# A decoder trunk on eight cores: mixer steps reordered, weight casts moved, one down-projection piece split over three chunks

## The diff under test

Twelve things differ. (1) In the first layer the cast jobs are dealt out by `FIRST`: one, one, two, two, four and four for tiles 1 to 6, two after the convolution and three in the first feed-forward tile. (2) For tiles after a layer's first, chunks 0 to 3 of `pre_scale` run on ScalarE, the others on VectorE. (3) VectorE runs the first half of `pre_norm` after the gated products 2 and 3, and `branch_scale` of C after the second half. (4) The statistic of branch C has the bank SF instead of one of the ring's, and that of A the bank SM. (5) At tile 0 of the second layer the `pre` statistic of tile 1 comes after all four blocks of gate projections, and ScalarE's squares for it after the four tanh. (6) At tile 0 GpSimd makes the pool sums ahead of the pair sums. (7) At the layer boundary and at the end VectorE adds the residual. (8) Each part of x is then loaded once its own part is added. (9) The last `fpost` statistic sums four pairs, made by VectorE. (10) Down piece (0, 0), eight matmuls at j = 13, becomes 3, 3 and 2 at j = 12, 13 and 14. (11) Before the first two powers of a layer's feed-forward part GpSimd waits for the convolution's last group. (12) GpSimd's semaphore `g_fx` becomes `x_out`.

```diff
-EARLYJ = {11: (1, 0), 13: (0, 0), 18: (0, 1), 19: (1, 1)}
+EARLYJ = {11: (1, 0, 0, 8), 12: (0, 0, 0, 3), 13: (0, 0, 3, 6), 14: (0, 0, 6, 8), 18: (0, 1, 8, 16), 19: (1, 1, 8, 16)}
...
+def scaled(i, c):
+    l, t = divmod(i, NT)
+    if t > 0 and c < 4:
+        return "act", 4 * (i - l - 1) + c + 1
+    return "dve", 4 * (i + l) + c + 1
...
+FIRST = [0, 0, 1, 2, 4, 6, 10, 14, 14]
...
+    def stat_bank(kind):
+        return SF if kind in ("C", "fpost") else SM
...
-                    if tb == (3 if i == 0 else 1) and t < NT - 1:
+                    if tb == (3 if t == 0 else 1) and t < NT - 1:
                         stat("pre", i + 1)
...
+            def pre_scale(i):
+                l, t = divmod(i, NT)
+                b = x_load(1, l, t)[0]
+                act.wait_ge(v_xr, 2 * i + 1)
+                if i >= 2:
+                    act.wait_ge(*ready(("u", i - 2, 2)))
+                for c in range(4):
+                    act.activation(out=HTM[:, i % 2, c, :], in_=X[:, b, c, :], func=AF.Identity, scale=DV[:, l, c:c + 1],
+                                   bias=MOD[:, l, c:c + 1]).then_inc(a_ht, 1)
...
                     rstd("fpost", i - 1)
-                    if more:
-                        for q in range(4):
-                            pre_square(i + 1, q)
...
-                        if more and i > 0:
+                        if more and t > 0:
                             rstd("pre", i + 1)
                         if t > 0:
                             rstd("C", i - 1)
                             rstd("A", i - 1)
-                if i == 0:
-                    rstd("pre", 1)
+                if t == 0:
+                    if l > 0:
+                        for q in range(4):
+                            pre_square(i + 1, q)
+                    rstd("pre", i + 1)
                 act.wait_ge(v_vs, 2 * i + 2)
                 for c in range(3):
                     act.wait_ge(*ready(("u", i, c)))
                     act.activation(out=UU[:, c, :], in_=out_bank(("u", i, c)), func=AF.Gelu).then_inc(fb[RING[("u", i, c)][0]], 1)
+                if more:
...
+                if more:
+                    pre_scale(i + 1)
...
-                for c in range(8):
+                for c in range(4 if t > 0 else 0, 8):
...
+            def add_f(i, m):
+                b = x_load(2, i // NT, i % NT)[0]
+                v.wait_ge(v_yf, 4 * i + m + 1)
+                v.tensor_tensor(out=YF[:, 2 * m:2 * m + 2, :], in0=X[:, b, 2 * m:2 * m + 2, :], in1=YF[:, 2 * m:2 * m + 2, :], op=ALU.add).then_inc(x_out, 1)
...
                         post_f(i - 1, m)
+                        add_f(i - 1, m)
...
-                if t < NT - 1 and i > 0:
-                    pre_norm(i + 1, 0)
                 gated(l, i, 2)
                 gated(l, i, 3)
+                if 0 < t < NT - 1:
+                    pre_norm(i + 1, 0)
                 if i == 0:
                     pool_weights(l)
                     sgu_bias()
-                    pre_norm(1, 0)
-                if t > 0:
-                    branch_scale(l, i - 1, "C")
+                if t == 0:
+                    pre_norm(i + 1, 0)
                 if t == 0:
                     first_tokens(l, i)
                 if t < NT - 1:
                     pre_norm(i + 1, 1)
+                if t > 0:
+                    branch_scale(l, i - 1, "C")
+                if t < NT - 1:
                     pre_scale(i + 1)
                 if t > 0:
                     branch_scale(l, i - 1, "A")
...
+                if i == L * NT - 1:
+                    for q in range(4):
+                        add_pair("fpost", i, q)
...
-                for job in JOBS[JPT * t:JPT * t + JPT][part::parts]:
+                jobs = JOBS[JPT * t:JPT * t + JPT] if l > 0 else JOBS[FIRST[t]:FIRST[t + 1]]
+                for job in jobs[part::parts]:
...
+            def pool_sums(i):
+                for c in range(2):
+                    g.wait_ge(*freed(("z", i, c)))
+                g.wait_ge(g_halo, i + 1)
+                n = step(g.tensor_tensor(out=PA[:, :, 1:527], in0=ZC[:, :, 1:527], in1=ZC[:, :, 0:526], op=ALU.add))
+                g.wait_ge(g_self, n)
+                g.tensor_tensor(out=PB[:, :, 3:527], in0=PA[:, :, 3:527], in1=PA[:, :, 1:525], op=ALU.add).then_inc(g_pool, 1)
...
-                    cast_jobs(0, t - 1, 0, 2)
-                for c in range(2):
-                    g.wait_ge(*freed(("z", i, c)))
-                g.wait_ge(g_halo, i + 1)
-                n = step(g.tensor_tensor(out=PA[:, :, 1:527], in0=ZC[:, :, 1:527], in1=ZC[:, :, 0:526], op=ALU.add))
-                g.wait_ge(g_self, n)
-                g.tensor_tensor(out=PB[:, :, 3:527], in0=PA[:, :, 3:527], in1=PA[:, :, 1:525], op=ALU.add).then_inc(g_pool, 1)
+                    cast_jobs(0, t, 0, 2)
+                if t > 0:
+                    pool_sums(i)
...
+                    if i == 0 and j in (0, 3, 5):
+                        cast_job(0, JOBS[16 + (0, 3, 5).index(j)])
...
+                g.wait_ge(*ready(("cv", l, NG - 1)))
+                if l == 0:
+                    for job in JOBS[14:16]:
+                        cast_job(0, job)
...
-                        sp.wait_ge(g_fx, 4 * i)
...
+                            sp.wait_ge(x_out, 4 * (i - 1) + h + 1)
+                            x_part(x_load(1, l, 1)[0], src, h)
```

More of the change, by code:

```diff
@@ L61, in sums @@
 def sums(kind, i):
-    return 4 if kind in ("post", "fpre") and i % NT == 0 else SUMS[kind]
+    return 4 if kind in ("post", "fpre") and i % NT == 0 or (kind, i) == ("fpost", L * NT - 1) else SUMS[kind]
 def stat_order():
@@ L87 @@
 ST = {s: n for n, s in enumerate(STATS)}
-SN = [sum(k != "C" for k, _ in STATS[:n]) for n in range(len(STATS))]
 PAIR0, SUM0, SUM_OF_PAIR, STAT_OF_SUM = {}, {}, [], []
@@ L111, in ring_order @@
                 keys += [("ga", i, b, h) for h in range(2)]
-                if b == 2 and t > 0:
-                    keys.append(("st", i - 1))
             keys += [("u", i, c) for c in range(3)]
@@ L124, in ring_order @@
             n += 1
-            if g == 7:
-                out.append((("st", l * NT + NT - 1), n % 6))
-                n += 1
         for t in range(-1, NT):
@@ L349, in build @@
     v_ht = sem("v_ht")
+    a_ht = sem("a_ht")
     v_yts = sem("v_yts")
@@ L378, in build @@
     x_add = sem("x_add")
-    g_fx = sem("g_fx")
+    x_out = sem("x_out")
     def ready(key):
@@ L386, in freed @@
         return fb[b], n + 1
+    def stat_bank(kind):
+        return SF if kind in ("C", "fpost") else SM
     def stat_done(n):
-        kind, i = STATS[n]
-        return ready(("st", i)) if kind == "C" else (p_st, SN[n] + 1)
+        return p_st, n + 1
     def stat_read(n):
-        kind, i = STATS[n]
-        return freed(("st", i)) if kind == "C" else (a_ln, SN[n] + 1)
+        return a_ln, n + 1
     def out_bank(key):
@@ L440, in stat @@
                 n = ST[(kind, i)]
[L441 to L447, removed]
+                out = stat_bank(kind)[:]
+                same = [s for s in range(n) if stat_bank(STATS[s][0]) is stat_bank(kind)]
+                if same:
+                    pe.wait_ge(*stat_read(same[-1]))
                 if kind == "fpost" and i < (L - 1) * NT:
@@ L453, in stat @@
                     mm = pe.matmul(out, lhsT=onesb[:], rhs=BT[:, b, :] if nb == 4 else BS[:, (b0 + b) % 3, :], start=b == 0, stop=b == nb - 1)
-                mm.then_inc(p_ring if kind == "C" else p_st, 1)
+                mm.then_inc(p_st, 1)
             def mod_group(g):
@@ L486, in mixer_in @@
                         if tb == 0:
-                            pe.wait_ge(v_ht, 8 * i + kc + 1)
+                            eng, n = scaled(i, kc)
+                            pe.wait_ge(a_ht if eng == "act" else v_ht, n)
                         mm = pe.matmul(out[:, 0:384], lhsT=HT[:, kc, tb * 128:(tb + 1) * 128], rhs=WV[:, kc, :], start=kc == 0, stop=kc == 7)
@@ L587, in mod_quarter @@
                     i = l * NT + t
-                    last = ("fpost", i - 1) if t > 0 else ("A", i + NT - 1)
+                    last = ("fpost", i - 1) if t > 0 else ("C", i + NT - 1)
                     pe.wait_ge(*stat_read(ST[last]))
@@ L642, in ffn @@
                     if j in EARLYJ:
-                        m, p = EARLYJ[j]
-                        if p == 0:
+                        m, p, k0, k1 = EARLYJ[j]
+                        if k0 == 0:
                             if more:
@@ L648, in ffn @@
                                 pe.wait_ge(a_yf, 8 * (i - 1) + 7 + m)
-                        piece(i, m, p)
+                        piece(i, m, p, k0, k1)
                     if more and j == POSTJ:
@@ L715, in rstd @@
                     act.wait_ge(*rstd_used(*STATS[n - 3]))
[L716 to L721, removed]
+                act.activation(out=SS[:, n % 3, :], in_=stat_bank(kind)[:], func=AF.Ln, scale=1.0 / DIV[kind], bias=EPS).then_inc(a_ln, 1)
                 act.wait_ge(*stat_read(n))
```

(31 more changed lines are left out.)

## The program it belongs to

```python
# D_MODEL 1024, BATCH 8 (one per core), SEQ 4096, DEPTH 2, D_FF 2816
for l in range(DEPTH):
    sh1, sc1, g1, sh2, sc2, g2 = split(silu(c) @ mod_w[l] + mod_b[l], 6)
    h = rms_norm(x, mix_pre_g[l]) * (1.0 + sc1) + sh1
    z_a, z_b, z_c = split(h @ w_in[l], [768, 1536])            # 1792 columns
    y_a = spatial_gating(gelu(z_a), ...)    # u * (masked 128x128 per head @ layer_norm(v) + b)
    y_b = silu(layer_norm(causal_conv31(a * sigmoid(g))))      # a, g = split(z_b)
    y_c = trailing_means_2_4_8_16(z_c) - z_c, through 4 small matmuls
    y = concat(rms_norm(y_a), rms_norm(y_b), rms_norm(y_c)) @ w_out[l]
    x = x + g1 * rms_norm(y, mix_post_g[l])
    h = rms_norm(x, ffn_pre_g[l]) * (1.0 + sc2) + sh2
    ug, uv = split(causal_conv3(h @ ffn_up[l]), 2)
    y = (gelu(ug) * uv) @ ffn_down[l]
    x = x + g2 * rms_norm(y, ffn_post_g[l])
```

## Where the time went without the edit

| | |
|---|---|
| median of the runs, slowest core | 3221.51 us (lowest 3219.6) |
| the profiled execution | 3214.01 us, its span 3212.5 us |
| busy: PE, DVE, ACT, POOL | 2744.9, 2189.6, 1877.0, 1495.9 us |
| second layer's mixer, six stretches of 30 us from 1740 to 1920 us: PE busy | 23.89 to 27.57 us |
| the same: DVE busy | 25.53 to 28.52 us |
| the same: ACT busy | 17.15 to 20.88 us |
| 190 to 220 us (first layer's mixer): PE, DVE, ACT busy; DMA share | 4.58, 0.00, 0.00 of 30 us; 0.99 |
| 100 to 345 us: x loads (512 KB each), median from issue to landing | 40.7 us |
| the last feed-forward tile's end: last down matmul to last add | 3179.42 to 3197.83 us |

### Its profile

How to read it: one execution, slowest core, us unless ns; L and a number is a source line. 1 busy time by engine, 2 the same in 40 slices (tenths; PEclk the granted TensorE clock), 3 DMA queues, 4 the chain that set the end, 5 groups by cost and what they waited for, 6 DMA issues and landing times.

```text
span 3212.5 us, 52724 instructions; the slowest of 8 cores (3184.5 to 3212.5 us)
## 1 busy us (share of the span) xinstructions
PE 2744.9 (85%) x14852; PEld 1319.2 (41%) x14852; DVE 2189.6 (68%) x3701; ACT 1877.0 (58%) x2845; POOL 1495.9 (47%) x1025
## 2 busy tenths in 40 slices
PE   3746874999999999999976888589999999999996
PEld 1423362444444444444433445334444444444432
DVE  2846845768677686866757886376868677687673
ACT  2534624675757667576535663367675766767652
POOL 2523521447465564755544552024546455464543
PEclk9979966999999999999998997689999999999998
DMA  9789465578696776856933214724545455454542
GB/s 184 135 142 151 104 144 173 135 185 216 173 226 187 209 182 194 215 168 188 237 95 124 74 43 107 217 82 153 182 155 176 162 176 177 159 182 147 172 156 100
DMA packets 170484, 512.80 MB, mean 160 GB/s; under 512 B 17680, under 2 KB 55440, under 8 KB 167696
## 3 DMA queue, kind: packets, MB, share of 16 engines
q1 hardware_dynamic: 149120, 437.81, 42.7%
q0 software_dynamic: 21088, 71.62, 15.8%
HBM read 524.36 MB, written 91.37 MB: 192 GB/s over the span
## 4 chain that ended last, share of the span: by engine, by line
PE 56%; DVE 12%; ACT 10%; issue 8%; DMA 6%; SPq 3%; POOL 3%; another core or an unknown queue 2%; DVEq 0%; ACTq 0%; POOLq 0%
PE P L628 28%; PE P L604 10%; PE P L580 6%; PE P L503 4%; DVE R L1299 2%; DMA R<-down_b 2%; ACT R L874 2%; DVE R L1093 2%; DMA R<-taps_b 1%; DVE X L1003 1%; PE P L488 1%; DMA X<-x_fm 1%; DVE R L1065 1%; PE P L515 1%
## 5 line engine op out<-in xcount | busy, mean ns | idle before, releaser
L628 PE MATMUL P<-R 128*128 128x512 bf16 x5632 | 1279.7, 382 | 87.8 <-DVE R L1302 57.8
L628 PEld LDWEIGHTS P<-R 128*128 128x128 bf16 x5632 | 544.8, 98 | 770.1 <-issue 144.3
L890 ACT ACTIVATE R<-P,PV 128x510 f32<-128x510 f32 x704 | 541.0, 775 | 522.3 <-PE P L628 483.3
L1553 POOL TENSOR_TENSOR R<-R 128x512 bf16<-128x512 f32 x352 | 452.9, 1287 | 693.5 <-ACT R L895 683.2
L604 PE MATMUL P<-R 128*128 128x512 bf16 x2816 | 623.7, 379 | 6.9 <-DMA R<-down_b 6.9
L1302 DVE SCALAR_TENSOR_TENSOR R<-P,PV,R 128x510 f32<-128x510 f32 x704 | 526.6, 748 | 75.4 <-DVE R L1299 2.7
L1299 DVE SCALAR_TENSOR_TENSOR R<-P,PV,R 128x511 f32<-128x511 f32 x704 | 527.7, 750 | 50.3 <-DVE R L1294 1.1
L1419 POOL TENSOR_TENSOR SQ<-SQ 128x1024 f32<-128x1024 f32 x120 | 298.2, 2485 | 513.3 <-ACT SQ L923 283.0
L604 PEld LDWEIGHTS P<-R 128*128 128x128 bf16 x2816 | 274.6, 98 | 338.7 <-issue 10.5
L1294 DVE SCALAR_TENSOR_TENSOR R<-P,PV,CORR 128x2 f32<-128x2 f32 x704 | 148.9, 211 | 285.8 <-ACT R L890 284.9
L580 PE MATMUL P<-R 128*128 128x512 bf16 x1024 | 243.4, 383 | 1.7 <-ACT R L820 1.7
(11 more groups left out here) (155 smaller groups left out, 3048.5 us busy)
## 6 DMA issues: line engine op xcount, KB each, us to landing
R<-up_b SPq DMA_DIRECT2D x352, 512.0 KB, 4.1
R<-down_b SPq DMA_DIRECT2D x128, 512.0 KB, 5.0
X<-x_fm SPq DMA_DIRECT2D x64, 512.0 KB, 14.1
X<-xs_s SPq DMA_DIRECT2D x64, 512.0 KB, 5.6
R<-down_b SPq DMA_DIRECT2D x64, 384.0 KB, 4.1
up_b<-up_c POOLq DMA_DIRECT2D x22, 1024.0 KB, 15.0
xs_s<-R SPq DMA_DIRECT2D x32, 512.0 KB, 11.0
out_fm<-R SPq DMA_DIRECT2D x32, 512.0 KB, 6.8
```

Of the source, the lines that this page charges most:

```text
L628: mm = pe.matmul(P[:, 2 * (j % 2) + g, :], lhsT=WU[s][:, kc, g * 128:(g + 1) * 128], rhs=HTF[:, kc, :], start=kc == 0, stop=kc == 7)
L890: act.activation(out=ACC[:, n % 3, g, 2:T], in_=P[:, 2 * (j % 2) + g, 2:T], func=AF.Identity, scale=PV[:, l, PV_FW + 88 + jj:PV_FW + 89 + ...
L1553: g.tensor_tensor(out=AT[:, j - 1, :], in0=ACC[:, k % 3, 0, :], in1=ACC[:, k % 3, 1, :], op=ALU.mult).then_inc(g_at, 1)
```

## Timing with the edit

Run time went down by 2.3%.

The changed kernel takes 3147.7 us (median; 3143.95 to 3148.74) where the kernel before took 3219.6 and 3221.51 us. The ratio is 0.9772, with a 95% interval of 0.9748 to 0.9795: about 73 us less. The two profiled executions differ by somewhat less, 66 us (3214.0 and 3148.3 us).

The account below looks back on a forecast made before the run. It took TensorE to pace the feed-forward parts and VectorE to be busiest or near it in both mixers. Gains of 45 + 18 + 13 + 2 = 78 us gave 3143 us, range 3110 to 3185.

Parts of the forecast that it names:

- the weight casts: First layer's mixer: casts dealt out later let x load sooner, gaining 45 of ScalarE's 62.6 us of waits.
- the steady mixer tiles: Both layers' mixers: four scalings move to ScalarE, 2.1 us leave VectorE per tile; 1.5 us gained in each of 12 tiles.
- the layer boundary: Between layers: VectorE's earlier adds, loads of x by pieces and two projection blocks ahead of the statistic gain 13 us.
- the end: End of the kernel: two GpSimd sums fall away, gaining 2 us.
- fear of tiles 6 and 7: First mixer: later casts starve x, returning 30 of 45 us; ScalarE eats 18 us; 3191 us; within 2% given 0.31.
- the gated products ahead of the norm: Mixer tiles: this reordering, with 2.1 us less on VectorE, was counted towards the 1.5 us gained per tile.
- The spread piece: Feed-forward: dealing eight matmuls out over three chunks changes neither engine's total, so nothing was counted.

## Afterwards

### Why the prediction was right, and which terms missed

The prediction said 3143 us, a gain of 78 us in four terms: 45 us for the weight casts, 18 us for the steady mixer tiles, 13 us for the layer boundary and 2 us for the end. Measured were 3147.7 us and about 73 us. The main cause is that the weight casts no longer starve the loads of x in the first layer's mixer: with the casts alone dealt out as before, 34 of the 73 us were lost again. The sum was right, and so was the mechanism of this largest term, but the casts and the end were mis-sized in opposite directions, and the reason given for the boundary holds in part.

- **The main cause, casts that starve the loads of x: right mechanism, net size too large.** The prediction took 45 of 62.6 us of waits for x as gained, all of it in the first layer's mixer. With the cast jobs alone dealt out as before, the mixer took 350.0 us instead of 308.6 us, the waits of ScalarE for x were 60.2 us as they had been (62.6 us), and the kernel's ratio to the kernel before was 0.9877 against 0.9772: 34 us. The mixer's part, 41 us, was sized well; 14.5 us of the waits were left. What the prediction left out is that five casts still have to run somewhere. The two behind the convolution meet the loads of its output and of x, which land 7 us later, and that stretch became 13.4 us longer; with those two moved away it was 10.2 us shorter, but the first feed-forward tile, which then had five casts, was 7.4 us longer. The Trainium skill ("Trainium Kernel Development and Optimization", Key Constraints) says that DMAs issued from the SP, ACT and POOL queues run on the same 16 engines and interleave; the traces agree, as an x load from SP landed in 40.7 us beside three casts per tile from GpSimd's queue and in 16.6 us beside fewer.

- **Its fear of tiles 6 and 7: hardly borne out.** The strongest way to the other side was that the casts, moved to later tiles, would starve x again and return 30 us of the gain. One wait for x of 14.5 us was left from tile 3 to tile 6, and only tile 5 is long for it, 42.8 us against 35.9 and 35.3 us of its neighbours.

- **Steady mixer tiles: about 18 us predicted, about 22 us measured.** It reckoned 1.5 us for each of 12 tiles from 2.1 us less on VectorE (the 3.4 us of waits per tile that it set beside this are nearer 3.6 us, at 36 us a tile; its sum does not use them). The second layer's tiles 2 to 6 fell by 1.7 us each (35.9 to 34.2 us). With all of the scaling on VectorE again and the new order kept, these tiles took 36.3 us, tile 1 took 33.9 us instead of 29.5 us, and the kernel's ratio was 0.9839, which is 22 us. One half of the reason was wrong: the gated products ahead of the norm contribute nothing by themselves. They take the wait away from the u projection (22.3 us in 220 us before, 1.4 us in 185 us with the order alone), and it comes back at the next tile's v projection (19.2 us), because the same VectorE time still stands before the scaled operand. Only taking work off VectorE shortened the tile.

- **Layer boundary: 13 us predicted; the first two tiles of the second mixer lost 12.1 us, but 4.7 us of it belong to the scaling.** With all of the scaling on VectorE again these two tiles took 89.3 us, where the changed kernel takes 84.6 us and the kernel before 96.7 us; so 7.4 us are left for this term. The prediction gave it to VectorE's faster adds, to loads by parts and to two blocks of projections moved ahead, as if they added up. The runs fit causes that replace each other. With the adds on GpSimd again the two tiles took 83.8 us, and with the order of before 83.3 us. In the latter, x comes sooner: the statistic is complete 7.6 us earlier than before and the tile is 7.9 us shorter. In the changed kernel the adds end no sooner than before (23.7 against 23.8 us into the tile) and the statistic comes 1.4 us earlier, yet the tile is 6.3 us shorter, since TensorE has done two more blocks of projections by then. This is read from the traces; a kernel that lacks both the new order and the earlier x was not run, nor the changed kernel with x loaded as a whole.

- **The end: 2 us predicted, 13.3 us measured; in proportion, the term that missed most.** The prediction counted two GpSimd sums that fall away, and these are worth 3 us (8.5 to 5.2 us from the last down matmul to the first multiply). It put two other pieces at nothing; the table that it went by ended the adds at 3197.83 us, where they ran to 3202.27 us and the span to 3212.5 us. Multiplies and adds took 13.4 us with GpSimd adding beside VectorE and 9.9 us with VectorE alone, and the drain that closes GpSimd ended 10 us after its last add, 7 us later than the store needed. With the adds back on GpSimd the last tile and the end took 10.6 us longer, though the kernel's ratio rose by only 5 us, within the noise of the ratios.

- **The spread piece: nothing predicted, nothing measured.** With the eight matmuls in one block again a feed-forward tile took 135.5 us instead of 135.6 us, and the kernel 3137.2 us, a ratio of 0.9746 (0.9723 to 0.9770) against 0.9772 (0.9748 to 0.9795).

The four terms come to 30 us (41 less 11) for the casts, 22 us for the scaling, 7 us for the rest of the boundary and 13 us for the end: some 72 us, where the stages of the two traces differ by 65.6 us and the ratio gives 73 us. That the sum came within 5 us of the forecast is in part luck: the casts came out 15 us and the boundary 6 us below it, the end 11 us and the scaling 4 us above.

### What to carry to other kernels

Background transfers that a later phase needs are priced where they land, not only where they leave: list the loads that are waited for in the new place before moving them there, and spread them over phases in which no load is on the chain. A change of order inside a loop whose busiest engine stays as busy moves a wait to the next matmul group; look there before counting it as gained. Two changes that fill the same wait do not add up, and taking back one of them shows the value of neither: take back both as well. At the end of a kernel, read from the last store's issue to the span's end: an engine that did nothing but the last small adds can hold the end by its own drain.

### What the runs showed of the hardware that was not expected

- GpSimd's closing drain took 14.35 us on every core before, from 2.0 us ahead of its last add's start to 10 us behind its end, and 10.69 us after, where it began with a last sum of 1.27 us and had ended 33.7 us before the end of the span. With the residual adds back on GpSimd it took 13.8 us, again on every core, and from the last add's end to the span's end it was 9.6 us. Before, VectorE's closing drain ended 0.05 us after its last multiply, and SyncE's took 7 ns.

- A VectorE multiply of 128x1024 f32 with two inputs in SBUF took 1.22 us alone and 3.36 us while GpSimd's adds ran, and GpSimd's add took 3.3 us then and 2.33 us alone; the pair got through one piece per 3.28 us, where VectorE alone did multiply and add in 2.46 us. The Trainium skill ("SBUF — State Buffer", SBUF: two separate sides) calls the port pair that the two share "an exclusive lock, not a bandwidth split", also for a VectorE instruction with two SBUF inputs against a GpSimd instruction that reads SBUF; the trace agrees, as 3.28 us is close to the 3.55 us of the two alone one after the other, and not to the 2.33 us of the longer one.

- The same happened at the layer boundary in the changed kernel: VectorE's second multiply and add took 2.96 and 2.77 us beside GpSimd's pool sums and 1.2 us otherwise, so that all four parts of x were added at 23.7 us after the tile's start, no earlier than by GpSimd before (23.8 us).
